# Block compression in a decoder layer: hidden units in the rows, token data as the moving operand

**Profile.** The page is one execution under the profiler, slowest core; times in us unless marked ns, Lnnn a source line. Parts: engine busy times, 40 slices in busy tenths (PEclk is TensorE's granted clock), DMA queues, the critical chain, the costliest instruction groups (busy, mean ns, idle before and its releaser), DMA issues. The chain is left out here.

```text
span 691.4 us, 16315 instructions; the slowest of 8 cores (678.2 to 691.4 us)
## 1 busy us (share of the span) xinstructions
PE 578.9 (84%) x7020; PEld 469.9 (68%) x7020; DVE 417.8 (60%) x655; ACT 298.2 (43%) x450; POOL 131.7 (19%) x106
## 2 busy tenths in 40 slices
PE   3999999999888876797387877887977588899996
PEld 2788788888885655466156766776866466678885
DVE  3851419756237762686866545554532479799994
ACT  5712201102127552575454534444422175787772
POOL 0131312225000000111626535444300000000000
PEclk9999999999899998699778989999897579999999
DMA  8421111124518572000022010301101079699970
GB/s 234 171 67 55 60 33 52 40 62 127 175 40 250 173 202 94 1 1 1 1 78 77 4 33 4 95 4 64 35 9 58 2 246 308 237 318 341 324 277 31
DMA packets 22534, 75.82 MB, mean 110 GB/s; under 512 B 2624, under 2 KB 3520, under 8 KB 22080
## 3 DMA queue, kind: packets, MB, share of 16 engines
q1 hardware_dynamic: 22320, 74.75, 34.1%
q10 hardware_dynamic: 144, 0.04, 0.0%
HBM read 73.21 MB, written 0.52 MB: 107 GB/s over the span
## 5 line engine op out<-in xcount | busy, mean ns | idle before, releaser
L332 PE MATMUL psum<-u,split 128*128 128x512 f32 (+1 forms) x248 | 93.2, 376 | 13.2 <-DVE u L387 11.0
L563 DVE TENSOR_TENSOR last_split<-kept,last_split 128x1024 fp32r<-128x1024 f32 x80 | 93.3, 1221 | 4.3 <-ACT last_split L558 4.3
L333 PE MATMUL psum<-u,split 128*128 128x512 f32 (+1 forms) x248 | 92.1, 371 | 0.0
L334 PE MATMUL psum<-u,split 128*128 128x512 f32 (+1 forms) x248 | 92.0, 371 | 0.0
L558 ACT ACTIVATE last_split<-kept 128x1024 fp32r<-128x1024 f32 x80 | 78.5, 1053 | 0.0
L278 ACT ACTIVATE split<-raw 128x1024 fp32r<-128x1024 f32 x16 | 17.0, 1062 | 116.7 <-PE psum L334 111.0
L263 POOL TENSOR_TENSOR split<-raw,split 128x1024 fp32r<-128x1024 f32 x16 | 40.4, 2525 | 131.7 <-ACT split L278 131.7
L332 PEld LDWEIGHTS psum<-u,split 128*128 128x128 f32 x248 | 47.2, 190 | 23.6 <-DVE u L387 11.5
L571 PE MATMUL psum<-last_split,own_split 128*128 128x512 f32 x144 | 58.3, 405 | 5.1 <-DVE own_split L2135 2.2
L573 PE MATMUL psum<-last_split,own_split 128*128 128x512 f32 x144 | 56.9, 395 | 0.0
L572 PE MATMUL psum<-last_split,own_split 128*128 128x512 f32 x144 | 56.8, 395 | 0.0
(11 more groups left out here) (295 smaller groups left out, 1240.4 us busy)
## 6 DMA issues: line engine op xcount, KB each, us to landing
kept<-w_last SPq DMA_DIRECT2D x80, 512.0 KB, 7.1
raw<-w_first SPq DMA_DIRECT2D x16, 512.0 KB, 3.9
raw<-w_own SPq DMA_DIRECT2D x12, 512.0 KB, 6.8
tiles_rk<-x SPq DMA_DIRECT2D x8, 512.0 KB, 11.3
attn_tiles<-w_own SPq DMA_DIRECT2D x6, 512.0 KB, 7.4
kept<-w SPq DMA_DIRECT2D x2, 1024.0 KB, 8.2
attn_tiles<-w_tok SPq DMA_DIRECT2D x1, 1120.0 KB, 8.6
tiles_rk<-w_own SPq DMA_DIRECT2D x2, 512.0 KB, 5.6
```

Source lines behind the costliest of these rows:

```text
L332: pe.matmul(out, W[:, s, 0, c, :], hi_of(U)[:, c, cols], start=c == 0, stop=False)
L333: pe.matmul(out, W[:, s, 0, c, :], lo_of(U)[:, c, cols], start=False, stop=False)
L334: last = pe.matmul(out, W[:, s, 1, c, :], hi_of(U)[:, c, cols], start=False, stop=c == KC - 1)
L563: dve.tensor_tensor(self.W[s][:, 1], self.raw[self.raw_slot(u)[0]], self.W[s][:, 0].bitcast(F32), ALU.subtract).then_inc(self.split[s], 1)
```

**Starting point.**

- three runs: 691.82, 695.25, 695.32 us; median 695.25
- profiled execution: 693.22 us; span of its slowest core 691.4 us (all cores 678.2 to 691.4)
- busy share: TensorE 84%, VectorE 60%, ScalarE 43%, GpSimd 19%
- mean granted TensorE clock, median of the dies: 0.927 and 0.930
- compress, from its first instruction to the attention's: 243.7 to 276.0 us
- the two loads of w1, 1 MB each: 8.2 us from issue to landing (median)
- the gate product (line 2041), 558 to 560 us: granted clock 0.50
- granted clock 252 to 268 us, 268 to 276, 276 to 282: 0.89, 0.83, 0.50

**Reference program.**

```python
def compress_blocks(kv, pos, w1, w2):
    S = kv.shape[2]
    n_cmp = (S - CMP_BLOCK) // CMP_STRIDE + 1          # (1024 - 32) // 16 + 1 = 63
    idx = (jnp.arange(n_cmp) * CMP_STRIDE)[:, None] + jnp.arange(CMP_BLOCK)[None, :]
    blocks = kv[:, :, idx] + pos                       # cmp_pos: 32 places x 64
    flat = blocks.reshape(blocks.shape[:3] + (CMP_BLOCK * HEAD_DIM,))
    return jax.nn.gelu(flat @ w1) @ w2                 # 2048 -> 128 -> 64
...
    k_cmp = rms_norm(compress_blocks(heads(kc), cmp_pos[0], cmp_w1[0], cmp_w2[0]), k_gain[0])
    v_cmp = compress_blocks(heads(vc), cmp_pos[1], cmp_w1[1], cmp_w2[1])
...
    kk = hd(k * k_k)
    kk = kk * lax.rsqrt(jnp.maximum(jnp.sum(kk * kk, axis=-1, keepdims=True), 1e-24))
```

**Modification.** The layout of KV becomes place x column: for each of the 16 places, 63 columns of group 0, 63 of group 1, and one column with the positions. VectorE fills it by copies without adding anything, across partitions where that is needed, with tokens read 16 elements apart and written contiguously. TensorE takes w1 as stationary operand and 127 columns of KV as moving one, so that hidden units stand in rows; keys and values write banks 6 and 7. The last column's result is a bias, copied out and added to the other 126 columns. The two transposes and their copy are dropped; w2 is halved beforehand in place of it. ScalarE takes the root for the time mixing ahead of the squares of the compressed keys, and ends with an exponential whose result nobody reads. The shifts by DMA are gone, and the loads are issued one behind the other.

```diff
@@ -672,27 +672,26 @@
 
 
 
-    PER = T // 16
-    BLOCKS = PER + NCMP
+    BLOCKS = 2 * NCMP
+    COLS = BLOCKS + 1
     MASKS_IN = WK.at(18000, KEYS)
     W1 = WK.at(6144, 2, 16, CMP_HID)
-    KV = WK.at(10240, 2, 2, 1024)
-    MOVE = WK.at(14336, 2, 1024)
-    H = WK.at(16576, 2, CMP_HID)
-    Q = WK.at(17088, 2, CMP_HID)
-    HT = WK.at(17600, 4, PER)[:, :, 0:NCMP]
+    KV = WK.at(10240, 2, 16, COLS)
+    H = WK.at(16576, 2, BLOCKS)
+    Q = WK.at(17088, 2, BLOCKS)
     SQC = WK.at(17856, NCMP)
     KR = WK.at(17856 + NCMP, NCMP)
-    SHIFTED = 1024 - 16
+    BIAS, NEXT = WK.at(17856 + 2 * NCMP, 2), WK.at(17858 + 2 * NCMP, 1)
+    low, high = slice(0, 64), slice(64, 128)
+    HIDDEN = PS[:, 6:8, 0:COLS]
     SQ = [WK.at(at, HALF) for at in (4096, 4608, 5120, 5632, 0, 512, 21696)] + [RJ[:, 13, HALVES[0]]]
     with ExitStack() as ctx:
         sem = ctx.enter_context(cleared_semaphores(nc, "c_"))
-        loaded, to_move, posed, masks, tail = (
-            sem(n) for n in ("loaded", "tomove", "posed", "masks", "tail"))
-        moved = [sem("moved_k"), sem("moved_v")]
-        hidden, copied, c_squared, inner, tanh, gelu, turned, turned_out, out2, k_sq, k_sum, k_root, step = (
-            sem(x) for x in ("hidden", "copied", "squared", "inner", "tanh", "gelu", "turned",
-                             "turnedout", "out2", "ksq", "ksum", "kroot", "step"))
+        loaded = [sem("loaded_k"), sem("loaded_v")]
+        placed, masks = sem("placed"), sem("masks")
+        hidden, bias, biased, c_squared, inner, tanh, gelu, halved, out2, k_sq, k_sum, k_root, step = (
+            sem(x) for x in ("hidden", "bias", "biased", "squared", "inner", "tanh", "gelu", "halved", "out2", "ksq", "ksum",
+                             "kroot", "step"))
         spread_in, lora_loaded, squared, sums, clamped, root = (
             sem(x) for x in ("spreadin", "loraloaded", "rsquared", "rsums", "rclamped", "rroot"))
         masked, empty = (sem(x) for x in ("masked", "empty"))
@@ -705,53 +704,41 @@
         @block.sync
         def _(sp):
             for v in range(2):
-                sp.dma_start(W1[:, v], w1_in[:, v]).then_inc(loaded, 16)
-                sp.wait_ge(to_move, 2 * v + 2)
-                sp.dma_start(KV[64:128, v, 0, 0:SHIFTED], MOVE[0:64, v, 0:SHIFTED]).then_inc(moved[v], 16)
-                sp.dma_start(KV[0:64, v, 1, :], MOVE[64:128, v, :]).then_inc(moved[v], 16)
+                sp.dma_start(W1[:, v], w1_in[:, v]).then_inc(loaded[v], 16)
             sp.dma_start(MASKS_IN, masks_in).then_inc(masks, 16)
             sp.dma_start(SPREAD, spread_by).then_inc(spread_in, 16)
             sp.dma_start(LORA, lora_in.rearrange("p (x n) -> p x n", x=2)).then_inc(lora_loaded, 16)
-            for v in range(2):
-                sp.wait_ge(moved[v], 32)
             sp.wait_ge(spread_in, 16)
             sp.wait_ge(lora_loaded, 16)
 
         @block.vector
         def _(dve):
-            def with_position(dst, rows, v, second, done_):
-
-                at = 16 * second
-                n = 1024 - at
-                dve.tensor_tensor(dst[:, 0:n].rearrange("p (n s) -> p n s", s=16),
-                                  NSA[rows, 6 + v, at:1024].rearrange("p (n s) -> p n s", s=16),
-                                  POS[rows, v, at:at + 16].unsqueeze(1).to_broadcast([64, n // 16, 16]),
-                                  ALU.add).then_inc(done_, 1)
-
-            low, high = slice(0, 64), slice(64, 128)
-            dve.memset(KV[high, :, 0, SHIFTED:1024], 0.0).then_inc(tail, 1)
+            for second, r in enumerate((low, high)):
+                dve.tensor_copy(KV[r, :, :, BLOCKS], POS[r, :, 16 * second:16 * second + 16]).then_inc(placed, 1)
             for v in range(2):
-                with_position(MOVE[low, v, :], low, v, 1, to_move)
-                with_position(MOVE[high, v, :], high, v, 0, to_move)
-                with_position(KV[low, v, 0, :], low, v, 0, posed)
-                with_position(KV[high, v, 1, :], high, v, 1, posed)
+                for second, r in enumerate((low, high)):
+                    for g, from_ in enumerate((low, high)):
+                        at = 16 * second
+                        dve.tensor_copy(KV[r, v, :, g * NCMP:(g + 1) * NCMP],
+                                        NSA[from_, 6 + v, at:at + 16 * NCMP].rearrange("p (n s) -> p s n", s=16)).then_inc(placed, 1)
+            dve.tensor_scalar(W2, W2, 0.5, None, ALU.mult).then_inc(halved, 1)
 
             dve.wait_ge(sums, 1)
             dve.tensor_scalar(R, PS[0:SUM_ROWS, 0, :], 1e-24, None, ALU.max).then_inc(clamped, 1)
             dve.wait_ge(masks, 16)
             dve.tensor_copy(MASKS, MASKS_IN).then_inc(masked, 1)
-            dve.wait_ge(hidden, 2)
-            dve.tensor_copy(H[0:BLOCKS], PS[0:BLOCKS, 7, 0:2 * CMP_HID].rearrange("p (v n) -> p v n", v=2)).then_inc(copied, 1)
+            for v in range(2):
+                dve.wait_ge(hidden, v + 1)
+                dve.tensor_copy(BIAS[:, v:v + 1], HIDDEN[:, v, BLOCKS:COLS]).then_inc(bias, 1)
+                dve.wait_ge(bias, v + 1)
+                dve.tensor_scalar(H[:, v], HIDDEN[:, v, 0:BLOCKS], BIAS[:, v:v + 1], None, ALU.add).then_inc(biased, 1)
 
             dve.wait_ge(c_squared, 1)
-            dve.tensor_scalar(Q[0:BLOCKS], Q[0:BLOCKS], 0.044715, 1.0, ALU.mult, ALU.add).then_inc(step, 1)
+            dve.tensor_scalar(Q, Q, 0.044715, 1.0, ALU.mult, ALU.add).then_inc(step, 1)
             dve.wait_ge(step, 1)
-            dve.tensor_tensor(Q[0:BLOCKS], Q[0:BLOCKS], H[0:BLOCKS], ALU.mult).then_inc(inner, 1)
+            dve.tensor_tensor(Q, Q, H, ALU.mult).then_inc(inner, 1)
             dve.wait_ge(tanh, 1)
-            dve.scalar_tensor_tensor(H[0:BLOCKS], Q[0:BLOCKS], 1.0, H[0:BLOCKS], ALU.add, ALU.mult).then_inc(gelu, 1)
-            dve.wait_ge(turned, 1)
-            dve.tensor_scalar(HT, PS[:, 4, 0:4 * PER].rearrange("p (a n) -> p a n", a=4)[:, :, 0:NCMP], 0.5, None,
-                              ALU.mult).then_inc(turned_out, 1)
+            dve.scalar_tensor_tensor(H, Q, 1.0, H, ALU.add, ALU.mult).then_inc(gelu, 1)
             dve.wait_ge(out2, 1)
             dve.wait_ge(empty, 1)
             dve.tensor_copy(VC[0:NCMP], PS[0:NCMP, 6, 0:2 * HD].rearrange("p (g d) -> p g d", g=2))
@@ -766,31 +753,23 @@
                 pe.wait_ge(squared, n + 1)
                 last = pe.matmul(PS[0:SUM_ROWS, 0, :], SUM_BY[:, n // 2, n % 2 * SUM_ROWS:(n % 2 + 1) * SUM_ROWS], SQ[n], start=n == 0, stop=n == N_UNITS - 1)
             last.then_inc(sums, 1)
-            pe.wait_ge(tail, 1)
-
             for v in range(2):
-                pe.wait_ge(loaded, 16 * v + 16)
-                pe.wait_ge(posed, 2 * v + 2)
-                pe.wait_ge(moved[v], 32)
-                kv = KV[:, v].rearrange("p g (n s) -> p (g n) s", s=16)
+                pe.wait_ge(loaded[v], 16)
+                pe.wait_ge(placed, 4 * v + 6)
                 for p in range(16):
-                    last = pe.matmul(PS[0:BLOCKS, 7, v * CMP_HID:(v + 1) * CMP_HID], kv[:, 0:BLOCKS, p], W1[:, v, p, :],
-                                     start=p == 0, stop=p == 15)
+                    last = pe.matmul(HIDDEN[:, v], W1[:, v, p, :], KV[:, v, p, :], start=p == 0, stop=p == 15)
                 last.then_inc(hidden, 1)
 
             pe.wait_ge(clamped, 1)
             scores_of_all(pe, PS, NSA, 0)
+            pe.wait_ge(halved, 1)
             pe.wait_ge(gelu, 1)
-            for v in range(2):
-                last = pe.transpose(PS[:, 4, v * 2 * PER:v * 2 * PER + BLOCKS], H[0:BLOCKS, v, :], cst(A, "ident")[0:BLOCKS, 0:BLOCKS])
-            last.then_inc(turned, 1)
-            pe.wait_ge(turned_out, 1)
             for g in range(2):
-                pe.matmul(PS[64 * g:64 * g + 64, 5, 0:NCMP], W2[:, 0, :], HT[:, g, :], start=True, stop=True)
+                pe.matmul(PS[64 * g:64 * g + 64, 5, 0:NCMP], W2[:, 0, :], H[:, 0, g * NCMP:(g + 1) * NCMP], start=True, stop=True)
             for g in range(2):
-                last = pe.matmul(PS[0:NCMP, 6, g * HD:(g + 1) * HD], HT[:, 2 + g, :], W2[:, 1, :], start=True, stop=True)
+                last = pe.matmul(PS[0:NCMP, 6, g * HD:(g + 1) * HD], H[:, 1, g * NCMP:(g + 1) * NCMP], W2[:, 1, :], start=True,
+                                 stop=True)
             last.then_inc(out2, 1)
-            pe.wait_ge(copied, 1)
             pe.wait_ge(k_sq, 1)
             pe.matmul(PS[:, 7, 0:NCMP], cst(A, "blockones"), SQC, start=True, stop=True).then_inc(k_sum, 1)
 
@@ -801,16 +780,17 @@
                 act.activation(SQ[n], RJ[:, 4 + j, HALVES[h]], ACT.Square, scale=par(A, KK + 2 * j)).then_inc(squared, 1)
             act.activation(GATES, GATES, ACT.Tanh, scale=0.5)
             act.activation(RJ[0:64, 12, :], RJ[0:64, 12, :], ACT.Tanh)
-            act.wait_ge(copied, 1)
-            act.activation(Q[0:BLOCKS], H[0:BLOCKS], ACT.Square).then_inc(c_squared, 1)
+            act.wait_ge(biased, 2)
```

(8 more changed lines are left out.)

**Estimate beforehand.** The prediction took TensorE's first-weights product and the dependent chain to the compressed keys, about 32 us before the attention's barrier, as the path: 6.6 + 1.5 + 0.2 = 8.3 us off 695.25 gives 687.0 us, range 683.8 to 690.8.

**Effect.** Run time went down by 1.0%.

The changed kernel takes 686.99 us (median of 6 runs), the kernel before 693.19 us in the same series. The ratio is 0.9898, with a 95% interval of 0.9871 to 0.9924, or 7.1 us less (5.3 to 8.9), while the two medians lie 6.2 us apart. In a later series the same kernel came to 0.9892 (0.9866 to 0.9918).

The account below looks back on a forecast made before the run.

Parts of the forecast that it names:

- Contiguous weights halve the product, 6.6 us: TensorE's product with the first weights: 64 records at 0.12 us take 7.7 us instead of 14.3, so 6.6 us less.
- The waits for DMA shifts give 1.5 us: Before the product's two runs: the 1.06 and 0.76 us waits for DMA shifts go, counted as 1.5 us for both.
- The tail gives 0 to 0.5 us: Hidden units to compressed keys: dropped transposes and copy (1.0 us) and moved root table load, against added work; 0 to 0.5 us saved.
- the expected loss: At the stage's end: the exponential's table load ends after the keys and holds the barrier, counted within the tail's 0 to 0.5 us.
- The copies keep up: VectorE's copies ahead of the product: at 1.2 us each the last ends by 254, before the second half can start at 255.5.
- The way to slower, copies of 3.6 us: VectorE's gapped, cross-partition copies at 3.6 us each end near 273 us; kernel takes 704 us; slower given 0.02.
- All of it lies on the path: Stage before the attention: the whole 8.3 us shortens the kernel, since the attention starts at the barrier.

**Why the prediction was right, and where it was wrong.**

The main cause. The compression's product is 32 multiplications of 128 columns that leave 64 records on TensorE. The kernel before read one operand 64 bytes apart, and a record came every 0.215 us; with both operands contiguous one comes every 0.112 us, and the product takes 7.03 us instead of 13.54, or 13.74 with the waits in its middle (means of 8 cores). Putting the gap back into the data or into the weights w1 of the changed kernel gave 13.64 and 13.63 us, in stages 6.8 and 6.6 us longer; those kernels took 694.0 us (0.9971 of the kernel before beside it, interval 0.994 to 1.0002) and 692.7 us (0.9952, 0.9927 to 0.9977), where the changed one took 687.0 (0.9898). The swap of roles gives nothing by itself: with the data stationary as before and no gap, a record came every 0.111 us as well. Contiguous operands are 6.5 of the stage's 7.5 us.

The forecast of the time was 687.0 us, 8.3 us less, and 686.99 us were measured, ratio 0.9898 (0.9871 to 0.9924). That the two times agree so closely is luck. The forecast set out from 695.25 us, the median of three runs, where the kernel before took 693.19 us in the series of the result; that was 2.1 us too high, and the saving was forecast too large by about as much (8.3 us, where the medians differ by 6.2 and the ratio says 7.1, 5.3 to 8.9). Its steps:

- *Contiguous weights halve the product, 6.6 us.* The size was right: 6.5 us. It was worked out from the gate product, whose records at half clock were 0.236 us apart, so 0.12 at full clock; the changed product had 0.112. But the reason given was the load of the weights alone, and that was half of it. With contiguous weights and the data read 64 bytes apart, the loads stayed at 206 ns, while the multiplications went from 275 to 393 ns and the whole gain of the product was gone. It takes both: contiguous weights, and data that VectorE has written contiguously before they move, which the forecast did not name as a condition. The Trainium skill has this rule (Advanced Engine Details and Errata, Memory Cachelines): SBUF is read in lines of 16 bytes, and accesses that go to another line each time pay. These runs agree, for both operands: 0.216 us instead of 0.112. They tried no distance but 64 bytes, so where the cost begins is not shown.
- *The waits for DMA shifts give 1.5 us.* This term was mis-sized; it was worth 0.6 us. With the shifts moved to VectorE and nothing else changed, the stage took 31.48 us instead of 32.04, and the kernel 694.4 us, ratio 0.9984 (0.9954 to 1.0013). The 1.06 and 0.76 us of waiting were read from the slowest core, and in that trace only one other of the eight cores waited at the product's start (0.42 us), while a third lost 0.2 us between the halves; that is 0.3 us in the mean. The first two had a granted clock of 1.00 in the sums ahead of the product, and the first 12 sums took 5.39 us. On the other six the clock fell to 0.50 (1.2 GHz) for a part of the sums, which then took 6.9 to 8.4 us, so the sums and not the shifts set the product's start. The other 0.3 us lie ahead of the product, where the clock alone moves the time by as much (9.17 to 9.50 us among the seven profiled runs without shifts).
- *The tail gives 0 to 0.5 us.* It gave 0.4 (8.64 to 8.25 us), and the expected loss was there: the exponential's table load held the barrier. Without it the tail was 7.58 us, so it costs 0.67 us, and the attention (54.19 us against 54.38) was no slower, since there the load runs beside VectorE's first drain.
- *The copies keep up.* They did: about 1.02 us each instead of the 1.2 assumed. They ended before the product began on seven of the eight cores, by 0.4 to 1.7 us, and held it back on none. The way to slower, copies of 3.6 us, did not occur. That this step carried weight is seen from a kernel that kept the old roles and the additions of positions, and dropped only the gap and the DMA shifts: its additions took 1.88 us each, TensorE waited 2.2 us for them in the mean, and it took 689.2 us, ratio 0.993 (0.99 to 0.9959), where the changed kernel had 0.9892. The position column and its bias are thus worth most of the 3.3 us between the two stages (27.67 and 24.37 us), by turning additions into copies.
- *All of it lies on the path.* The stage lost 7.5 us and the kernel 7.1 (5.3 to 8.9), with the attention unchanged within 0.3 us.

The sum of the savings was 8.3 us for the 7.5 that the stage lost: the waits were counted 0.9 us too large, the product 0.1 too large and the tail 0.2 too small. What stays open: the changed kernel with the gap put back into w1 had a ratio of 0.9952 (0.9927 to 0.9977), lower than the 0.9 us of its stage against the kernel before explain. So the stages show that the gap costs 6.6 us, and the kernel's time gives only about 4 of them back. One profiled run of each cannot place the rest: the stretch behind the attention, the same code in all kernels, took between 358.2 and 360.5 us (mean of 8 cores) in the eight traces.

**What to carry to other kernels.**

Lay both operands of a small f32 multiplication contiguously along the dimension that is read, and let the engine that has to touch the data anyway pay for the gap: here VectorE paid 0.34 us more per copy (1.02 us instead of 0.68), hidden, and TensorE got 6.5 us back on the path. Compare the distance of records with that of a contiguous product of the same shape elsewhere in the trace; here, at 64 bytes and 128 columns, a factor of two was the sign. Compare at the same granted clock, since at 0.50 the two layouts could not be told apart (0.215 us a record with the gap, 0.213 without).

Before a wait on the slowest core is counted as a gain, look at whether the other cores have it: here two of eight did. Before a table is loaded ahead of a barrier, look at whether the next stage would have hidden the load: here it held the barrier for 0.67 us, and the attention was no slower without it.

**What the runs showed of the hardware that was not expected.**

- A gap of 64 bytes costs the same in either operand of TensorE: 13.64 us (gap in the moving data) and 13.63 us (gap in the stationary w1) for 7.03. It is seen in the loads (311 ns for 192, gap in w1) or in the multiplications (393 ns for 275, gap in the data).
- At a granted clock of 0.50 the gap cost nothing more. In the kernel before, 15 records on the slowest core ran at 0.50 and stood 0.215 us apart, as far as those at 1.00 (0.217). Without a gap 16 records at 0.50 stood 0.213 us apart, where those at 1.00 stood 0.111 apart.
- VectorE pays for it too. A copy of 64x1008 elements took 0.68 us read contiguously and 1.02 us read 64 bytes apart; an addition took 1.21 us, and 1.88 us in the layout by place. The Trainium skill (VectorE: DVE Perf Modes, What auto-detection actually checks) says that an operation with a single source and both tensors in SBUF, with outer sizes even or equal, may run at two elements a cycle, and one with two sources in f32 may not; 0.68 against 1.21 us agrees with it.
- Where TensorE's product starts is partly the clock's doing. The sums of squares ahead of it run at a granted clock of 0.50 on one core and of 1.00 on another. The windows of core 3 and, below, of core 2 of the changed kernel (engines busy with counts, then granted clock, DMA share, GB/s); the first started its product 10.6 us into the stage, the second 7.7 us:

```profile
247.00:249.00 2.00, 2.00 (x4) 0.71 (x3) 1.94 (x3) 2.00 (x4) 0.00 (x0) 0.50 1.03 381
...
245.00:247.00 2.00, 2.00 (x6) 0.68 (x5) 1.94 (x3) 1.98 (x3) 0.00 (x0) 1.00 1.03 430
```
